# A hybrid decoder trunk on eight cores: part of the transposes of the MLP's input moved from TensorE to the DMA engines

## The diff under test

Tiles of the MLP from the third block on (DT = NT + 4: MLP tiles 4 to 16, 13 of the 17) no longer go through TensorE and PSUM. SyncE issues one DMA transpose for each, from `xn` straight into the tile's place in `h2T`, as soon as `xn` is written and the last `up` of the block that used that place is through. VectorE waits for the DMA and applies scale and shift to `h2T` in place; for tile 9 it multiplies `h2T` into `tmpG`, and GpSimd adds the shift, as before. The first `up` of a block waits for a new semaphore, `h2_ready`. The first four MLP tiles keep the transpose on TensorE.

```diff
--- before.py
+++ after.py
@@ -26,6 +26,8 @@
 LAG = 3
 NBLK = 9
 NU = NBLK * NE
+
+DT = NT + 4
 
 VECS = (1, 0, 2, 4, 3, 5)
 
@@ -217,7 +219,8 @@
         if u < NU:
             yield "up", u
             for n in norms_in(u):
-                yield "T", n
+                if n < DT:
+                    yield "T", n
         if u == 3:
             yield "out", LAST
         if u in SEL_IN:
@@ -460,6 +463,7 @@
         S_cast, T_ready = sem("S_cast"), sem("T_ready")
         x1_added, y_added, f_sq, f_ln, f_rstd, fin_done = [sem(n) for n in ("x1_added", "y_added", "f_sq", "f_ln", "f_rstd", "fin_done")]
         relu_done = sem("relu_done")
+        in_T, h2_ready, h2_scaled = [sem(f"in_T{i}") for i in range(2)], sem("h2_ready"), sem("h2_scaled")
         block = E(nc.Block())
 
         CONSTS_IN = 16 * 3
@@ -517,6 +521,17 @@
             return i - NB + 1
 
         U_SHIFTS = LAST - NB + 1
+
+        def h2_tile(j):
+
+            return h2T[(j // 2) % 2][:, :, (j % 2) * 128:(j % 2 + 1) * 128]
+
+        def transposed(n):
+
+            return in_T[n % 2], 16 * len([m for m in range(DT, n + 1) if m % 2 == n % 2])
+
+        def h2_count(j):
+            return len([m for m in range(DT - NT, j + 1) if m != SPOS])
 
         RELU = {}
         FILLS = [(u, f) for u in range(NU) for f in range(fills_of(u))]
@@ -712,7 +727,10 @@
                         pe.wait_ge(in_up[e], 16)
                     if e == 0:
                         for j in block_tiles(b8):
-                            emptied(("T", NT + j))
+                            if NT + j < DT:
+                                emptied(("T", NT + j))
+                            else:
+                                pe.wait_ge(h2_ready, h2_count(j))
                         if b8 == SPOS // 2:
                             pe.wait_ge(mod_s, 2)
                     per = 512 // T
@@ -860,6 +878,8 @@
                         filled(("bT", 3))
                     elif 1 < i < NB + 1:
                         act.wait_ge(xn_read, i - 1)
+                    elif i >= DT + 2:
+                        act.wait_ge(*transposed(i - 2))
                     elif i > 1:
                         filled(("T", i - 2))
                     act.activation(out=xn[i % 2][:, :], in_=xr[x_slot(i)], func=AF.Square, accum_out=ss[:, c:c + 1]).then_inc(sq_done, 1)
@@ -995,7 +1015,11 @@
                 elif what == "fin":
                     c = 3 * (i % 2)
                     x = xr[x_slot(NT + i)]
-                    filled(("T", max(n for n in range(NT, min(NT + 2 * (i // 2) + 4, 2 * NT)) if n % 2 == 0)))
+                    last = max(n for n in range(NT, min(NT + 2 * (i // 2) + 4, 2 * NT)) if n % 2 == 0)
+                    if last < DT:
+                        filled(("T", last))
+                    else:
+                        act.wait_ge(*transposed(last))
                     act.wait_ge(y_added, 2 * (i + 1))
                     if i >= 2:
                         act.wait_ge(fin_done, i - 1)
@@ -1176,6 +1200,23 @@
                     c = 3 * (i % 2) + 2
                     dve.tensor_scalar(out=xn[i % 2][:, :], in0=xr[x_slot(i)], scalar1=ss[:, c:c + 1], scalar2=None,
                                       op0=ALU.mult).then_inc(xn_ready, 1)
+                elif what == "T" and i >= DT:
+
+                    dve.wait_ge(modpost, 4)
+                    for j in (8, 9):
+                        emptied(("mod", j))
+                    dve.wait_ge(*transposed(i))
+                    if i == NT + SPOS:
+                        for half in range(2):
+                            take_tmp(half)
+                            tmp_read[half] = (mod_s, 2)
+                        dve.tensor_tensor(out=by_seq(tmpG[:, :]), in0=h2_tile(SPOS).rearrange("p k (s t) -> p k s t", s=16), in1=mod_bc(2),
+                                          op=ALU.mult).then_inc(h2_scaled, 1)
+                    else:
+                        for kc in range(8):
+                            d = dve.tensor_scalar(out=h_dst(i, kc), in0=h_dst(i, kc), scalar1=modT[:, 2, kc, 0:1],
+                                                  scalar2=modT[:, 3, kc, 0:1], op0=ALU.mult, op1=ALU.add)
+                        d.then_inc(h2_ready, 1)
                 elif what == "T":
                     b = U["T", i][0]
                     dve.wait_ge(modpost, 2 if i < NT else 4)
@@ -1492,7 +1533,10 @@
                     for half in range(2):
                         pool.dma_start(out=mix_chunk[5 + half], in_=w_out[:, half * 4 * D:(half + 1) * 4 * D]).then_inc(in_wo, 16)
                 elif what == "T":
-                    emptied(("T", i))
+                    if i == SPOS:
+                        emptied(("T", i))
+                    else:
+                        pool.wait_ge(h2_scaled, 1)
                     if i == SPOS:
                         dst = by_seq(hT[i % 2][:, :, :].rearrange("p k t -> p (k t)"))
                     else:
@@ -1631,6 +1675,12 @@
                 sp.wait_ge(x1_added, 2 * (j + 1))
                 sp.dma_start(out=x1d[j * 128:(j + 1) * 128, :], in_=xr[x_slot(j)]).then_inc(out_x[x_slot(j)], 16)
 
+            def transpose(n):
+
+                sp.wait_ge(xn_ready, n + 1)
+                filled(("up", NE * ((n - NT) // 2 - 2) + NE - 1, 1))
+                sp.dma_start_transpose(out=h2_tile(n - NT), in_=xn[n % 2][:, :]).then_inc(in_T[n % 2], 16)
+
             def load_brow(j):
                 sp.dma_start(out=modc[j % 2][17:18, :], in_=b_row[:, j * 512:(j + 1) * 512]).then_inc(in_brow, 16)
 
@@ -1675,11 +1725,15 @@
             load_x(LAST + 5)
             for j in range(NT):
                 n = NT + j
+                if j % 2 == 0 and n + 4 < 2 * NT:
+                    transpose(n + 4)
                 sp.wait_ge(fin_done, j + 1)
                 dst = ys if j == SPOS else yp[row_of(j) * 128:(row_of(j) + 1) * 128, :]
                 sp.dma_start(out=dst, in_=xr[x_slot(n)]).then_inc(out_x[x_slot(n)], 16)
                 if n + NX < 2 * NT:
                     load_x(n + NX)
+                if j % 2 == 1 and n + 4 < 2 * NT:
+                    transpose(n + 4)
             for s in range(NX + 2):
                 sp.wait_ge(out_x[s], 16 * len([n for n in range(2 * NT) if x_slot(n) == s]))
             sp.wait_ge(out_cs, 16)
```

## The program it belongs to

```python
def rmsnorm(x, g):
    y = xf * lax.rsqrt(jnp.mean(xf * xf, axis=-1, keepdims=True) + EPS)
    return (y * g.astype(jnp.float32)).astype(x.dtype)
...
def layer(x, c, gla_state, conv_state, ...):
    mod = (jax.nn.silu(c) @ w_ada + b_ada)[:, None, :]
    sh1, sc1, g1, sh2, sc2, g2 = jnp.split(mod, N_MOD, axis=-1)
    h = rmsnorm(x, norm1_g) * (1 + sc1) + sh1
    m, gla_new, conv_new = mixer(h, gla_state, conv_state, ...)   # GLA heads and short convolution
    x = x + g1 * m
    h = rmsnorm(x, norm2_g) * (1 + sc2) + sh2                     # the h of the change
    f = jnp.square(jax.nn.relu(h @ w_up)) @ w_down                # 1024 -> 4096 -> 1024
    x = x + g2 * f
    return x, gla_new, conv_new
```

## Where the time went without the edit

| | |
|---|---|
| time, median of 3 runs | 906.55 us (905.74 to 908.84) |
| the profiled execution's own time | 906.69 us |
| span of its slowest core | 905.1 us (the cores: 896.6 to 905.1) |
| TensorE busy (matmul) | 819.8 us, 91% |
| TensorE weight loads, overlapping | 554.5 us, 61% |
| VectorE, ScalarE, GpSimd busy | 375.2 us (41%), 305.9 us (34%), 240.0 us (27%) |
| chain of work that ended last | TensorE 85%, DMA 7%, VectorE 2% |
| DMA | 80.19 MB, mean 89 GB/s |

### Its profile

The page is one execution under the profiler, slowest core; times in us unless marked ns, Lnnn a source line. Parts: engine busy times, 40 slices in busy tenths (PEclk is TensorE's granted clock), DMA queues, the critical chain, the costliest instruction groups (busy, mean ns, idle before and its releaser), DMA issues.

```text
span 905.1 us, 18993 instructions; the slowest of 8 cores (896.6 to 905.1 us)
## 1 busy us (share of the span) xinstructions
PE 819.8 (91%) x6966; PEld 554.5 (61%) x6966; DVE 375.2 (41%) x721; ACT 305.9 (34%) x784; POOL 240.0 (27%) x268
## 2 busy tenths in 40 slices
PE   1189969898969999797999999999999999999995
PEld 1134446476757777575666666666666666666663
DVE  1124625455565655462335234352343534425132
ACT  3136244346432644442322223222232222322121
POOL 4101336656755656362002020020200202002021
PEclk9999969999988999899999999999999999999998
DMA  9999512868222876379951102010020110201010
GB/s 191 170 180 170 96 41 79 176 190 141 72 65 59 209 154 131 92 146 185 173 133 46 49 1 94 1 62 33 1 93 1 57 39 1 94 1 48 1 46 25
DMA packets 16976, 80.19 MB, mean 89 GB/s; under 512 B 2020, under 2 KB 2804, under 8 KB 12152
## 3 DMA queue, kind: packets, MB, share of 16 engines
q0 software_dynamic: 5904, 40.41, 26.4%
q1 hardware_dynamic: 10984, 38.59, 12.9%
HBM read 96.65 MB, written 20.12 MB: 129 GB/s over the span
## 4 chain that ended last, share of the span: by engine, by line
PE 85%; DMA 7%; DVE 2%; issue 2%; ACT 2%; POOL 1%; POOLq 0%; DVEq 0%; ACTq 0%; SPq 0%
PE pb L543 53%; PE pb L738 26%; DMA wmix<-w_in_vg 3%; DMA wpre<-w_ada 2%; PE pb L589 1%; DMA x_spill<-xr 1%; PE pb L630 1%; DMA h2T<-xp 1%; PE pb L672 1%; PE pb L572 0%; PE pb L653 0%; PE pb L699 0%; DVE h2T L1197 0%; DMA xr<-x_spill 0%; PE pb L666 0%
## 5 line engine op out<-in xcount | busy, mean ns | idle before, releaser
L543 PE MATMUL pb<-h2T,wmix 128*128 128x256 bf16 (+3 forms) x1288 | 157.4, 280 | 6.8 <-DMA wmix<-w_in_vg 6.8
L1603 POOL TENSOR_TENSOR xr<-xr,tmpG 128x512 f32<-128x512 f32 x34 | 42.1, 1269 | 400.8 <-DVE tmpG L1367 400.8
L543 PEld LDWEIGHTS pb<-h2T,wmix 128*128 128x128 bf16 (+1 forms) x1288 | 120.7, 98 | 42.7 <-issue 9.5
L543 PE MATMUL pb<-h2T,wpre 128*128 128x256 bf16 (+1 forms) x1152 | 126.2, 268 | 0.1
L543 PE MATMUL pb<-hT,wmix 128*128 128x128 bf16 (+1 forms) x1768 | 111.2, 224 | 11.4 <-ACT G_s L846 7.9
L994 ACT ACTIVATE er<-pb 128x512 f32<-128x512 f32 x68 | 40.6, 597 | 237.3 <-PE pb L543 237.1
L543 PEld LDWEIGHTS pb<-h2T,wpre 128*128 128x128 bf16 x1152 | 108.1, 98 | 19.4 <-issue 0.2
L543 PEld LDWEIGHTS pb<-hT,wmix 128*128 128x128 bf16 (+1 forms) x1768 | 104.1, 100 | 15.7 <-issue 12.9
L994 ACT ACTIVATE u_p<-pb 128x512 f32<-128x512 f32 x68 | 40.6, 597 | 83.4 <-PE pb L543 83.4
L1548 POOL TENSOR_TENSOR xr<-xr,tmpG 128x512 f32<-128x512 f32 x30 | 37.9, 1265 | 82.6 <-DVE tmpG L1269 82.6
L543 PE MATMUL pb<-wmix,late 128*128 128x512 bf16 x208 | 49.9, 395 | 9.7 <-ACT late L979 7.6
(11 more groups left out here) (202 smaller groups left out, 1156.5 us busy)
## 6 DMA issues: line engine op xcount, KB each, us to landing
wpre<-w_ada POOLq DMA_DIRECT2D x12, 1024.0 KB, 18.2
xr<-x_spill SPq DMA_DIRECT2D x17, 512.0 KB, 4.0
yp<-xr SPq DMA_DIRECT2D x16, 512.0 KB, 2.8
x_spill<-xr SPq DMA_DIRECT2D x15, 512.0 KB, 3.9
xr<-xp SPq DMA_DIRECT2D x9, 512.0 KB, 4.5
wpre<-w_up POOLq DMA_DIRECT2D x4, 1024.0 KB, 10.7
wmix<-w_up POOLq DMA_DIRECT2D x4, 1024.0 KB, 21.4
wmix<-w_down POOLq DMA_DIRECT2D x4, 1024.0 KB, 22.9
```

The lines of the kernel that those rows point to most:

```text
L543: m = pe.matmul(out, lhsT=lhsT(kc), rhs=rhs(kc), start=(kc == 0), stop=(kc == nk - 1))
L1603: pool.tensor_tensor(out=x[:, half * 512:(half + 1) * 512], in0=x[:, half * 512:(half + 1) * 512], in1=tmpG[:, half * 512:(half + 1) * 512 ...
```

## A guess before measuring

The prediction took TensorE to bound the MLP; removing 13 transposes of 0.45 us, 5.85 us, from 906.55 us gave 900.7 us. It forecast 900.9 us, 899.3 to 904.0 us in 8 cases of 10.

## On the chip

Faster: a run takes 0.79% less time than it did.

The kernel takes 901.07 us with the change, against 907.1 us for the kernel before in the same comparison (medians of 5 runs each); the ratio is 0.9921, 95% interval 0.9896 to 0.9946. The ratio is of runs in which both dies ran undisturbed, so it is not quite the ratio of the two medians. The profiled execution took 899.33 us, its slowest core's span 897.8 us.

The account below looks back on a forecast made before the run.

Parts of the forecast that it names:

- What bounds the kernel there: In the MLP, TensorE sets the time, busy 100.00 of 100 us at a full granted clock; VectorE is busy 35.62 us.
- The sum: In the MLP, transposes of 13 tiles leave TensorE's queue: 13 x 0.45 = 5.85 us less, 906.55 - 5.85 = 900.7 us.
- The DMA's time: For a block's second tile, the DMA transpose of 256 KB takes an estimated 4 to 8 us, with 13.3 us to land.
- VectorE's work: In the MLP, VectorE's eight scale-and-shift operations stay, at most 2.10 us a tile as before, reading SBUF instead of PSUM.
- The way to the other side: A 20 us DMA transpose makes six blocks' second tiles 6.7 us late, 40 us in all, about 941 us; slower 0.11.
- The 13.3 us: Time a block's second tile has to land: from xn written at 672.61 us to up at 688.04 us, less 2.10 us.
- slower: The whole kernel gets slower with the change; chance 0.11, against 0.83 for faster by over 0.3% and 0.06 within 0.3%.

## Afterwards

### Why the prediction was right

**The main cause.** In the MLP the transposes of 13 tiles left TensorE's queue, and TensorE, which sets the time there, had nothing to wait for in their place: from 460 to 880 us the trace shows no wait of it. The MLP is 5.8 us shorter on every core (422.6 to 416.8 us between the same two matmuls), and with TensorE's transposes put back beside the DMA's, unread, it is 422.6 us again and the kernel takes 905.51 us against 906.23 us before (ratio 0.9996, 0.9982 to 1.0009).

**What bounds the kernel there.** The prediction took TensorE for the bound because it was busy 100.00 of 100 us at a full granted clock. After the change it is again busy 100.00 of 100 us, at a granted clock of 1.00; what was taken out came off the end whole.

**The sum.** It had 13 tiles at 0.45 us, the time of eight transposes in the chain, 5.85 us in all. Measured in the MLP: 5.8 us. The interval of the ratio, 0.9896 to 0.9946, is 4.9 to 9.4 us of 907.1: the sum lies in it, and the 5.8 us are known better from the trace than from the times, because the part ahead of the MLP scatters by more. The sum gave 900.7 us and the forecast said 900.9 us, without a term for the difference; that the median came out at 901.07 us, so close to it, is luck with an interval 4.5 us wide. The gain in the MLP is not.

**The DMA's time.** No row of the kernel before showed a DMA transpose; from a load of 512 KB in 4.0 us the prediction estimated 4 to 8 us. It takes 3.1 us from issue to landing (4.8 at most), so the estimate was too cautious, to no effect: 13.1 us are there, and with each transpose done three times the kernel still takes 901.26 us. VectorE then waits 25.3 us for the DMA in sum, and TensorE 0.7 us. The prediction let VectorE wait a little for the DMA; with the change alone it doesn't wait for it at all. The Trainium skill (VectorE: DVE Perf Modes, section "The three transpose paths") gives a 128x128 bf16 transpose 390 ns on TensorE and 1309 ns by DMA. No run here does one such block by DMA; on TensorE the trace before gives a single one in its queue 217 to 230 ns. For the choice made here neither is the price: in TensorE's queue eight blocks cost 0.45 us, and the DMA's 3.1 us for the same eight cost nothing that the runs show, because they lie beside TensorE's work.

**VectorE's work.** Its eight operations were taken as at most 2.10 us a tile, as before. This was wrong for a block's first tile, where they take 3.08 to 3.24 us; for the second they take 1.87 us. Neither is on the path, so the error didn't show in the time.

**The way to the other side.** The prediction gave a transpose of 20 us a time of about 941 us, by a second tile that comes 20 - 13.3 = 6.7 us late in six blocks. This failed in its size when it was tried: with each transpose done six times (19.4 us) the kernel takes 1001.93 us. The 13.3 us were read from a schedule in which the first tile is in time; a late first tile holds VectorE, with it the last norm of a finished tile, its store, and the load that the second tile needs, so that the second tile's `xn` itself comes later. TensorE waited 13.1 to 15.8 us a block, 86.0 us in sum, and the products behind the waits took 13.7 us more, at a granted clock of 0.54 to 0.66. The forecast gave "slower" a chance of 0.11, and it didn't come about.

### What to carry to other kernels

Where an engine is busy without a gap and at a full clock, an instruction taken out of its queue is worth its time in the chain, and work with a longer latency elsewhere is free as long as it lands inside the lead; here 3.1 us of DMA inside 13.1 us replaced 0.45 us of TensorE, 13 times. The lead is read as the distance from the producer's end to the consumer's start, less the work between. But it is a lead only as long as nothing upstream hangs on it: before a slow replacement is priced by "its time less the lead", follow what stands behind the wait in the waiting engine's program, since a store and a load further on can feed the delay back.

### What the runs showed of the hardware

VectorE's in-place operations on SBUF were held until a GpSimd operation that ran at the same time had ended. The eight in-place operations of a block's first tile take 3.13 us after the change, those of the second 1.87 us. GpSimd's adds of 1.27 us each run beside the first tile's, and not beside the second's. The timeline after the change:

```profile
647.17 4.95 POOL L1647 TENSOR_TENSOR xr<-xr,tmpG 128x512 f32<-128x512 f32 x4 [25.28 <-DVE tmpG L1408]
...
650.38 3.13 DVE L1217 TENSOR_SCALAR h2T<-h2T,modT 128x128 bf16<-128x128 bf16 x8
```

The eight operations by themselves (shortest, median and longest in ns):

```profile
L1217 DVE TENSOR_SCALAR h2T<-h2T,modT x8: 301/303/1302, 650.4 to 653.2; 128x128 bf16<-128x128 bf16 x8
```

Two of the eight are long, the first with 568 ns and the second with 1302 ns; the others take some 303 ns. The two together are 1.26 us over twice 303 ns, which is the whole difference of 3.13 - 1.87 us. The second begins near 650.85 us and ends near 652.15 us, where the four adds end (647.17 + 4.95 = 652.12 us).

Two more runs moved the operations against the adds. With each DMA transpose done three times, one first tile comes late enough to meet only the last add (535.72 + 4.95 = 540.67 us). Its first operation takes 796 ns, from 539.92 to 540.72 us, and the eight take 2.36 us:

```profile
535.72 4.95 POOL L1648 TENSOR_TENSOR xr<-xr,tmpG 128x512 f32<-128x512 f32 x4 [50.57 <-DVE tmpG L1409]
...
539.92 2.36 DVE L1218 TENSOR_SCALAR h2T<-h2T,modT 128x128 bf16<-128x128 bf16 x8 [0.91 <-DMA h2T<-xn]
```

With each done six times every first tile comes after the adds, and none of the 96 operations takes more than 315 ns:

```profile
L1218 DVE TENSOR_SCALAR h2T<-h2T,modT x96: 304/307/315, 492.4 to 930.3; 128x128 bf16<-128x128 bf16 x96
```

With the source in PSUM, before the change, the same eight operations took 2.10 us at the same place, beside the last of the same adds, and none of them took over 344 ns. The Trainium skill (SBUF — State Buffer, section "Who interferes with whom") says that VectorE in its two-port modes and GpSimd contend for a shared pair of ports, and that whichever issues first has it for its whole instruction while the other is fully blocked. The trace agrees with this: the long operations end where an add ends. Which mode VectorE was in, no run here shows. It costs nothing in this kernel, because VectorE is not on the path.

A DMA transpose of a 128x1024 bf16 tile from SBUF to SBUF took SyncE 1.22 us to issue and landed 3.1 us after the issue, less than the 4.2 us of a load of 512 KB from HBM in the same profile. One after the other, each waited for, six take 19.4 us.
